# The four sums of w_up blocks of each pair: adding DMAs from POOL's queue in place of VectorE additions

## The chip, the cores and the metric

One core of a Trainium2 chip runs the whole kernel as one program. The metric is device time in microseconds, the median of several runs of the same program. The kernel before took 1988.49 us (median of 3 runs, 1988.19 to 1991.27).

## The reference

The kernel computes one layer of a decoder trunk on x of 1024 tokens by 1024 features in float32: a first sub-layer with four token mixers and a gated merge, and then the MLP, with which this change deals:

```python
h = rms_norm(x, g_mlp[l]) * (1.0 + sc2) + sh2
x = x + gt2 * (jnp.square(jax.nn.relu(h @ w_up[l])) @ w_down[l])
```

w_up is 1024 x 4096 and w_down is 4096 x 1024, both float32.

## The kernel before

Each float32 product is made of three float32r products on TensorE: operands are split in a high part (ScalarE, `ACT.Copy` to float32r) and a low part (VectorE, the full value minus the high part), and `split_product` multiplies high by high, high by low and low by high.

The last stage, `stage_close`, works through w_up in 16 pairs b of two 128-column tiles. Pairs 0 and 1 are multiplied plainly. For each pair b from 2 to 15 (`PLAIN` is 2, `NB` is 16) the 2 x 2 block product (two column tiles by two halves of the contraction, against two token halves) is made of seven products instead of eight, named P1 to P7, by a Strassen-Winograd scheme. One product is 12 matmuls of 128x128 by 128x512. On TensorE the order is P1, P6, P5, P7 of a pair (`FIRST_PART`) and then P2, P3, P4 (`SECOND_PART`) of the pair before it.

Each product has a weight operand of 128 x 4 x 128. Four of them (P1, P2, P7, P4) begin as blocks a11, a12, a21, a22 of w_up, which SP loads by DMA (`load_unit`, L980, 256 KB each, four per pair by `load_ups`, in the order P7, P2, P1, P4) into ten `tl_unit` buffers. The other operands are sums, made by VectorE in `sum_units`:

- sum 1 (L1542), the operand of P5: s1 = a21 + a22, in `tl_unit_sum1`
- sum 2 (L1545), of P6: s2 = s1 - a11, in `tl_unit_sum2`
- sum 3 (L1548), of P7: a11 - a21, in the buffer of a21
- sum 4 (L1553), of P3: a12 - s2, in the buffer of a11, once P1's operand has been split

Each operand is then split into a slot, one of six: `split_slot` (ScalarE, L1152, "hi" below) and `low_slot` (VectorE, L1558, "lo" below). A slot is written again once the product six places earlier is done. On the token side, `difference` (L1603 to L1622) makes four operands `tl_t_full` once, before pair 2.

The orders of the engines are written out by hand. VectorE does in its turn for pair b: lo P2(b-1); combine 5 and 4 of b-2 (L1650, L1647), which add products for the output quadrants; lo P3(b-1), lo P4(b-1); combine 1 of b (L1635); four additions of `sum_hidden(b-2)` (L1662 to L1667); sums 1, 2, 3 of b+1; lo P1, lo P6 of b+1; sum 4; lo P5, lo P7 of b+1; combine 2 and 3 of b (L1641, L1644). ScalarE does: hi P2(b-1); relu and square of two quadrants of b-2 (L1196, L1198), the first of which waits for combine 5; hi P3, P4 of b-1; a copy of P1's product (L1208); relu and square of one quadrant; hi P1, P6, P5, P7 of b+1; relu and square of one more. SP does: `load_ups(b+1)`, whose loads of P1 and P4 wait for lo P3 and lo P4 of b-1 (their buffers), and then `store_hidden(b-2)`, three stores of 256, 512 and 1024 KB (L988, L991, L993). GpSimd (POOL) has nothing to do in this stretch.

Of the kernel before, what the change touches and what calls it, by code (L numbers as in the profile page):

```python
# [675 lines left out]
def stage_close(nc, k, dense, w_br, x, w_out, w_up, w_down, out):  # L676
# [9 lines left out]
    with ExitStack() as ctx:  # L686

        def at(name, kb, shape, dt=F32):
# [171 lines left out]

        SUMS = {P5: 1, P6: 2, P7: 3, P3: 4}

# [64 lines left out]
        def _(sp):  # L927
# [34 lines left out]
            def load_unit(kind, b, key):  # L962
# [153 lines left out]
        def _(act):  # L1116
# [61 lines left out]
            def finish(b, f, h):  # L1178
# [323 lines left out]
        def _(dve):  # L1502
# [30 lines left out]

            def sum_units(b, n):

                a11, a12, a21, a22 = (unit[unit_of("up", b, (p,))] for p in (P1, P2, P7, P4))
                s1, s2 = unit_sum
                step = 4 * (b - PLAIN) + n
                if n == 1:
                    for p in (P7, P4, P1):  # L1540
                        wait_unit(dve, "up", b, (p,))
                    nc.vector.tensor_tensor(s1[:, :, :], a21[:, :, :], a22[:, :, :], ALU.add).then_inc(unit_summed, 1)  # L1542
                elif n == 2:
                    dve.wait_ge(unit_summed, step - 1)
                    nc.vector.tensor_tensor(s2[:, :, :], s1[:, :, :], a11[:, :, :], ALU.subtract).then_inc(unit_summed, 1)  # L1545
                elif n == 3:
                    dve.wait_ge(unit_summed, step - 2)
                    nc.vector.tensor_tensor(a21[:, :, :], a11[:, :, :], a21[:, :, :], ALU.subtract).then_inc(unit_summed, 1)  # L1548
                else:
                    wait_unit(dve, "up", b, (P2,))  # L1550
                    dve.wait_ge(unit_summed, step - 1)
                    dve.wait_ge(slot_lo_ready, PLACE["up", b, (P1,)] + 1)
                    nc.vector.tensor_tensor(a11[:, :, :], a12[:, :, :], s2[:, :, :], ALU.subtract).then_inc(unit_summed, 1)  # L1553

            def low_slot(kind, b, key):
# [34 lines left out]
            def difference(n):  # L1590
# [10 lines left out]
                if n > 2:  # L1601
                    dve.wait_ge(t_step, n - 1)
                if n == 1:  # L1603
                    dve.wait_ge(h_lo_ready, TT)
                    dve.wait_ge(out_done, NH * TT)
                    nc.vector.tensor_tensor(t1, high(12), high(11), ALU.subtract).then_inc(t_step, 1)
                elif n == 2:
                    nc.vector.tensor_tensor(t2, low(12), low(11), ALU.subtract).then_inc(t_step, 1)
                elif n == 3:
                    nc.vector.tensor_tensor(t1, t1, t2, ALU.add).then_inc(t_step, 1)  # L1610
                elif n == 4:
                    nc.vector.tensor_tensor(t2, high(22), t1, ALU.subtract).then_inc(t_step, 1)
# [219 lines left out]
            for b in range(PLAIN, NB + 1):  # L1832
# [11 lines left out]
                if b + 1 < NB:  # L1844
                    for n in (1, 2, 3):
# [1250 lines left out]
```

## Time and profile before

| | |
|---|---|
| median of 3 runs | 1988.49 us |
| the profiled execution | 1990.35 us |
| its span, from first to last instruction | 1988.6 us |
| PE busy | 1927.7 us, 97% |
| DVE busy | 1191.7 us, 60% |
| ACT busy | 831.3 us, 42% |
| POOL busy | 227.2 us, 11% |
| mean granted TensorE clock | 0.992 of full speed |
| pairs 2 to 15 (P1 of pair 2 to P4 of pair 15) | about 1403 to 1678 us of the span |

The profile is of one execution. Times in it are from the start of the span. DMA shares are the mean busy share of the core's 16 DMA engines. Matmuls are pipelined, so a matmul of 0.39 us begins every 0.23 us.

### The profile page before, as it was taken

To read this page: it belongs to the slowest core of one execution; us is meant where nothing else is said; L and a number is where in the kernel's file an instruction comes from. 1 tells how busy PE (TensorE), PEld (TensorE's weight loads), DVE (VectorE), ACT (ScalarE), POOL (GpSimd) and SP (SyncE) were. 2 spreads that over 40 slices of the span, in tenths; PEclk is the share of its full clock that TensorE was granted. 3 is DMA by queue.
4 is the path that set the end of the run, shared out by engine and by line. 5 is a ranking of instruction groups with operands and counts; after the bars stand their busy time and mean duration, and the time that the engine had idled before them with its cause. 6 is when DMAs were issued, how large, how long until landed. Compare 5 with 4: busy or idle time off the path is not lost. (4 is left out here: it accounts for less than half of the span.)

```text
span 1988.6 us, 24178 instructions
## 1 busy us (share of the span) xinstructions
PE 1927.7 (97%) x9224; PEld 1551.3 (78%) x9224; DVE 1191.7 (60%) x1555; ACT 831.3 (42%) x1314; POOL 227.2 (11%) x136
## 2 busy tenths in 40 slices
PE   5999999999999999998999999999999999999999
PEld 4787888878766667876788788788788887888887
DVE  6545757101256666727657478667766765678855
ACT  5411111223466633164656255333455445444443
POOL 0121121211121225212101000000000000000000
PEclk9999999999999999999999999999999999999999
DMA  8345554323311242244122576501353546963343
GB/s 268 109 142 152 154 164 133 100 86 111 129 56 48 64 166 67 94 175 161 51 87 71 167 259 221 190 11 39 110 164 128 170 149 217 318 201 108 98 118 101
DMA packets 229004, 266.24 MB, mean 134 GB/s; under 512 B 12010, under 2 KB 157546, under 8 KB 228890
## 3 DMA queue, kind: packets, MB, share of 16 engines
q1 hardware_dynamic: 228720, 264.63, 42.0%
q8 instruction: 74, 1.21, 0.3%
q14 instruction: 40, 0.33, 0.1%
q10 hardware_dynamic: 170, 0.07, 0.0%
HBM read 187.46 MB, written 77.20 MB: 133 GB/s over the span
## 5 line engine op out<-in xcount | busy, mean ns | idle before, releaser
L663 PE MATMUL dn_ps<-h_hi,dn_hi 128*128 128x512 f32 (+1 forms) x1120 | 453.5, 405 | 16.0 <-ACT dn_out L156 5.1
L665 PE MATMUL dn_ps<-h_hi,dn_lo 128*128 128x512 f32 (+1 forms) x1120 | 440.2, 393 | 0.0
L664 PE MATMUL dn_ps<-h_lo,dn_hi 128*128 128x512 f32 (+1 forms) x1120 | 439.9, 393 | 0.0
L663 PEld LDWEIGHTS dn_ps<-h_hi,dn_hi 128*128 128x128 f32 (+1 forms) x1120 | 210.9, 188 | 84.2 <-issue 33.7
L156 ACT ACTIVATE dn_out<-dn_ps 128x512 f32<-128x512 f32 (+1 forms) x138 | 81.7, 592 | 424.1 <-PE dn_ps L665 402.8
L139 POOL TENSOR_TENSOR dn_lo<-dn_raw,dn_hi 128x1024 fp32r<-128x1024 f32 (+1 forms) x69 | 172.3, 2498 | 663.8 <-ACT dn_hi L135 663.8
L665 PEld LDWEIGHTS dn_ps<-h_hi,dn_lo 128*128 128x128 f32 (+1 forms) x1120 | 210.5, 188 | 47.9
L664 PEld LDWEIGHTS dn_ps<-h_lo,dn_hi 128*128 128x128 f32 (+1 forms) x1120 | 210.9, 188 | 43.1 <-issue 1.2
L1227 ACT ACTIVATE tl_ring_hi<-tl_cell 128x512 fp32r<-128x512 f32 x112 | 70.6, 630 | 140.7 <-PE mg_ps_y L665 126.5
L664 PE MATMUL mg_ps_y<-tl_ring_lo,tl_ring_hi 128*128 128x512 f32 x320 | 124.6, 389 | 0.0
L663 PE MATMUL mg_ps_y<-tl_ring_hi,tl_ring_hi 128*128 128x512 f32 x320 | 124.6, 389 | 0.0
L665 PE MATMUL mg_ps_y<-tl_ring_hi,tl_ring_lo 128*128 128x512 f32 x320 | 124.6, 389 | 0.0
L1699 DVE TENSOR_TENSOR tl_ring_lo<-tl_cell,tl_ring_hi 128x512 fp32r<-128x512 f32 x112 | 77.3, 690 | 64.6 <-ACT tl_ring_hi L1227 63.8
L555 DVE SCALAR_TENSOR_TENSOR ada_sum<-ada,cols,ada_sum 128x256 f32<-128x256 f32 (+1 forms) x140 | 105.7, 755 | 4.7
L1558 DVE TENSOR_TENSOR tl_slot_lo<-tl_unit,tl_slot_hi 128x512 fp32r<-128x512 f32 x78 | 52.2, 689 | 60.5 <-ACT tl_slot_hi L1152 60.5
L1694 DVE TENSOR_TENSOR tl_ring_lo<-tl_raw_hidden,tl_ring_hi 128x512 fp32r<-128x512 f32 x112 | 76.8, 686 | 12.6 <-ACT tl_ring_hi L1217 12.3
L1217 ACT ACTIVATE tl_ring_hi<-tl_raw_hidden 128x512 fp32r<-128x512 f32 x112 | 69.3, 619 | 21.2 <-DMA tl_raw_hidden<-hidden 21.1
L135 ACT ACTIVATE dn_hi<-dn_raw 128x1024 fp32r<-128x1024 f32 (+1 forms) x71 | 73.8, 1041 | 6.8 <-DMA dn_raw<-w_in_dram 6.8
L665 PE MATMUL mg_ps_y<-tl_t_hi,tl_slot_lo 128*128 128x512 f32 x196 | 76.3, 389 | 0.0
L664 PE MATMUL mg_ps_y<-tl_t_lo,tl_slot_hi 128*128 128x512 f32 x196 | 76.3, 389 | 0.0
L663 PE MATMUL mg_ps_y<-tl_t_hi,tl_slot_hi 128*128 128x512 f32 x196 | 76.3, 389 | 0.0
L561 DVE TENSOR_TENSOR mod<-ps_m,cols 128x2 f32<-128x2 f32 x24 | 3.5, 158 | 117.3 <-PE ps_m L474 117.3
(420 smaller groups left out, 3719.1 us busy)
## 6 DMA issues: line engine op xcount, KB each, us to landing
dn_raw<-w_in_dram SPq DMA_DIRECT2D x70, 512.0 KB, 4.3
tl_raw_hidden<-hidden SPq DMA_DIRECT2D x112, 256.0 KB, 2.7
ada<-w_ada_dram SPq DMA_DIRECT2D x24, 1024.0 KB, 8.0
proj<-dn_out SPq DMA_DIRECT2D x72, 256.0 KB, 2.3
logits<-dn_out SPq DMA_DIRECT2D x64, 256.0 KB, 2.3
tl_unit<-w_up_dram SPq DMA_DIRECT2D x64, 256.0 KB, 3.2
hidden<-tl_hidden_sum SPq DMA_DIRECT2D x16, 1024.0 KB, 4.9
tl_cell<-w_down_dram SPq DMA_DIRECT2D x64, 256.0 KB, 5.1
```

The source lines that it names most:

```text
L135: self.nc.scalar.activation(self.hi_at(j), self.raw_at(j), ACT.Copy).then_inc(self.hi_ready, 1)
L139: self.nc.gpsimd.tensor_tensor(self.lo_at(j), self.raw_at(j), self.hi_at(j).bitcast(F32), ALU.subtract).then_inc(self.lo_ready, 1)
L156: self.nc.scalar.activation(self.out[0:width, h, :], self.ps[0:width, h, :], ACT.Copy).then_inc(self.copied, 1)
L555: ins = nc.vector.scalar_tensor_tensor(out=total, in0=part, scalar=ck, in1=total, op0=ALU.mult, op1=ALU.add)
L663: nc.tensor.matmul(out, w_hi[:, t, :], x_hi[:, t, :], start=begin, stop=False, skip_group_check=reopened)
L664: nc.tensor.matmul(out, w_hi[:, t, :], x_lo[:, t, :], start=False, stop=False, skip_group_check=reopened)
L665: mm = nc.tensor.matmul(out, w_lo[:, t, :], x_hi[:, t, :], start=False, stop=end, skip_group_check=reopened)
L1217: nc.scalar.activation(ring_hi[2 * n % 9][:, :], raw_hidden[n % 3][:, :], ACT.Copy).then_inc(ring_hi_ready, 1)
L1227: nc.scalar.activation(ring_hi[(2 * n + 1) % 9][:, :], cell(w, t)[:, :], ACT.Copy).then_inc(ring_hi_ready, 1)
L1558: nc.vector.tensor_tensor(slot_lo[slot(j)][:, :, :], unit_at(kind, b, key), slot_hi[slot(j)][:, :, :].bitcast(F32), ALU.subtract).then_inc ...
L1694: nc.vector.tensor_tensor(ring_lo[r][:, :], raw_hidden[n % 3][:, :], ring_hi[r][:, :].bitcast(F32), ALU.subtract).then_inc(ring_lo_ready, 1)
L1699: nc.vector.tensor_tensor(ring_lo[r][:, :], own[:, :], ring_hi[r][:, :].bitcast(F32), ALU.subtract).then_inc(ring_lo_ready, 1)
```

## The change

The four sums of each pair from 2 to 15 are taken off VectorE. POOL issues four adding DMAs (`accum_op=ALU.add`, SBUF to SBUF, 256 KB each) per pair, in the order P5, P7, P6, P3, each waiting for what it reads:

- P5: `tl_unit_sum1`, into which SP has loaded a21, plus a22
- P7: the buffer of a21, plus a11
- P6: `tl_unit_sum2`, into which SP has loaded a11, plus `tl_unit_sum1`, after the addition for P5
- P3: the buffer of a11, into which SP has loaded a12, plus `tl_unit_sum2`, after the addition for P6

A DMA here only adds, so signs are turned: `difference` makes negated operands (three of its nine instructions become scalar_tensor_tensor), and the relu of two of the three combined quadrants gets scale -1. SP loads three more blocks of 256 KB per pair (`load_sum` twice, `load_again` once). `load_ups(b+1)` now starts with `load_again(b)` and `load_sum(b+1, 0)` and ends with `load_sum(b+1, 1)`, and `load_ups(3)` comes inside the loop, no longer directly behind `load_ups(2)`.

```diff
@@ sync
+            def load_again(b):
+                sp.wait_ge(slot_lo_ready, PLACE["up", b, (P1,)] + 1)
+                sp.wait_ge(third_ready[b % 2], 16 * (b // 2))
+                sp.dma_start(unit[unit_of("up", b, (P1,))][:, :, :], up_block(b, P2)).then_inc(again_in[b % 2], 16)
+
+            def load_sum(b, n):
+                if b == PLAIN:
+                    sp.wait_ge(slot_lo_ready, PLACE["plain", 1, (0, n)] + 1)
+                elif n == 0:
+                    sp.wait_ge(slot_lo_ready, PLACE["up", b - 1, (P5,)] + 1)
+                    sp.wait_ge(sum_ready[1], 16 * nth(b - 1))
+                else:
+                    sp.wait_ge(slot_lo_ready, PLACE["up", b - 1, (P6,)] + 1)
+                    sp.wait_ge(fourth_ready, 16 * nth(b - 1))
+                sp.dma_start(unit_sum[n][:, :, :], up_block(b, P7 if n == 0 else P1)).then_inc(sum_in[n], 16)
+
             def load_ups(b):
+                if b > PLAIN:
+                    load_again(b - 1)
+                load_sum(b, 0)
                 for p in (P7, P2, P1, P4):
                     load_unit("up", b, (p,))
+                load_sum(b, 1)
...
             load_ups(PLAIN)
-            load_ups(PLAIN + 1)
             for b in range(PLAIN, NB):
-                if b >= PLAIN + 1 and b + 1 < NB:
+                if b + 1 < NB:
                     load_ups(b + 1)
+                else:
+                    load_again(NB - 1)
                 store_hidden(b - PLAIN)
@@ scalar
-                if kind == "up" and key[0] in SUMS:
-                    act.wait_ge(unit_summed, 4 * (b - PLAIN) + SUMS[key[0]])
+                if kind == "up" and key[0] in (P5, P6, P7, P3):
+                    wait_sum(act, b, key[0])
...
-                        nc.scalar.activation(own, own, ACT.Relu).then_inc(clipped[q], 1)
+                        nc.scalar.activation(own, own, ACT.Relu, scale=1.0 if q == 1 else -1.0).then_inc(clipped[q], 1)
@@ gpsimd
+            def add_block(b, p):
+                if p == P5:
+                    pool.wait_ge(sum_in[0], 16 * nth(b))
+                    wait_unit(pool, "up", b, (P4,))
+                    nc.gpsimd.dma_start(flat(unit_sum[0][:, :, :]), flat(unit[unit_of("up", b, (P4,))][:, :, :]), accum_op=ALU.add).then_inc(sum_ready[0], 16)
+                elif p == P7:
+                    wait_unit(pool, "up", b, (P7,))
+                    wait_unit(pool, "up", b, (P1,))
+                    nc.gpsimd.dma_start(flat(unit[unit_of("up", b, (P7,))][:, :, :]), flat(unit[unit_of("up", b, (P1,))][:, :, :]),
+                                        accum_op=ALU.add).then_inc(third_ready[b % 2], 16)
+                elif p == P6:
+                    pool.wait_ge(sum_in[1], 16 * nth(b))
+                    pool.wait_ge(sum_ready[0], 16 * nth(b))
+                    nc.gpsimd.dma_start(flat(unit_sum[1][:, :, :]), flat(unit_sum[0][:, :, :]), accum_op=ALU.add).then_inc(sum_ready[1], 16)
+                else:
+                    pool.wait_ge(again_in[b % 2], 16 * (b // 2))
+                    pool.wait_ge(sum_ready[1], 16 * nth(b))
+                    nc.gpsimd.dma_start(flat(unit[unit_of("up", b, (P1,))][:, :, :]), flat(unit_sum[1][:, :, :]), accum_op=ALU.add).then_inc(fourth_ready, 16)
+
             dense.lower(pool, FROM + HALVES)
+            for b in range(PLAIN, NB):
+                for p in (P5, P7, P6, P3):
+                    add_block(b, p)
@@ vector
-                    for n in (1, 2, 3):
-                        sum_units(b + 1, n)
-                    for p in (P1, P6):
-                        low_slot("up", b + 1, (p,))
-                    sum_units(b + 1, 4)
-                    for p in (P5, P7):
+                    for p in FIRST_PART:
                         low_slot("up", b + 1, (p,))
```

## Rows read from the trace of the kernel before

**Rows 1.** Busy time by stretch: us, busy (instructions) per engine, PEclk, DMA share, GB/s.
```profile
1400.00:1500.00 100.00, 95.54 (x412) 78.57 (x411) 68.76 (x102) 45.31 (x76) 0.00 (x0) 0.97 0.41 132
1500.00:1600.00 100.00, 100.00 (x443) 82.82 (x442) 66.70 (x105) 50.38 (x87) 0.00 (x0) 1.00 0.47 149
```
**Rows 2.** Who waited for whom, 1400 to 1680 us: total us, times, longest.
```profile
ACT tl_slot_hi L1152 <- DVE tl_unit_sum L1545: 32.0, 13, 5.9
...
PEld mg_ps_y L663 <- DVE tl_slot_lo L1558: 7.1, 2, 4.9
```
**Rows 3.** The chain that ended last, in order of time, before P1(3): start, us.
```profile
1416.13 0.69 DVE tl_unit_sum L1542
...
1418.14 0.61 DVE tl_slot_lo L1558
1418.80 0.80 PE mg_ps_y L663
1419.59 0.43 PE mg_ps_y L664
```
**Rows 4.** VectorE's groups of instructions, 1180 to 1680 us: busy us, mean ns.
```profile
L1542 DVE TENSOR_TENSOR tl_unit_sum<-tl_unit,tl_unit 128x512 f32<-128x512 f32 x14 | 9.6, 685 | 0.3 <-DMA tl_unit<-w_up_dram 0.3
...
L1618 DVE TENSOR_TENSOR tl_t_full<-tl_t_full,tl_h_lo 128x2048 f32<-128x2048 f32 x1 | 2.3, 2292 | 0.0
```
**Rows 5.** The same view of the whole program, one scalar_tensor_tensor of this size.
```profile
L2708 DVE SCALAR_TENSOR_TENSOR gl_pre<-gl_pre,gl_mag 128x2048 f32<-128x2048 f32 x1 | 2.2, 2228 | 0.0
```
**Rows 6.** Timeline (start, us), TensorE's first weight loads of P6(10) and P6(11).
```profile
1557.07 0.19 PEld L663 LDWEIGHTS dn_ps<-tl_t_hi,tl_slot_hi 128*128 128x128 f32 x1
...
1576.11 0.19 PEld L663 LDWEIGHTS mg_ps_y<-tl_t_hi,tl_slot_hi 128*128 128x128 f32 x1
```
**Rows 7.** Timeline, VectorE: lo P3+P4(9), lo P6(11), combine 2+3(10), lo P2(10), combine 5(9).
```profile
1558.52 1.29 DVE L1558 TENSOR_TENSOR tl_slot_lo<-tl_unit,tl_slot_hi 128x512 fp32r<-128x512 f32 x2 [2.47 <-ACT tl_slot_hi L1152]
...
1565.88 0.69 DVE L1558 TENSOR_TENSOR tl_slot_lo<-tl_unit_sum,tl_slot_hi 128x512 fp32r<-128x512 f32 x1
...
1569.64 0.68 DVE L1641 TENSOR_TENSOR tl_square<-tl_first_product,mg_ps_y 128x512 f32<-128x512 f32 x1
1570.36 0.69 DVE L1644 TENSOR_TENSOR tl_square<-tl_square,mg_ps_y 128x512 f32<-128x512 f32 x1
1571.75 0.69 DVE L1558 TENSOR_TENSOR tl_slot_lo<-tl_unit,tl_slot_hi 128x512 fp32r<-128x512 f32 x1 [0.71 <-ACT tl_slot_hi L1152]
1573.81 0.69 DVE L1650 TENSOR_TENSOR tl_square<-tl_first_product,mg_ps_y 128x512 f32<-128x512 f32 x1 [1.36 <-PE mg_ps_y L665]
```
**Rows 8.** Timeline, ScalarE: hi P1(11), hi P2(10), relu after combine 5(9), hi P3+P4(10).
```profile
1562.31 0.63 ACT L1152 ACTIVATE tl_slot_hi<-tl_unit 128x512 fp32r<-128x512 f32 x1 [1.64 <-DMA tl_unit<-w_up_dram]
...
1571.09 0.63 ACT L1152 ACTIVATE tl_slot_hi<-tl_unit 128x512 fp32r<-128x512 f32 x1 [0.94 <-PE mg_ps_y L665]
1574.53 0.63 ACT L1196 ACTIVATE tl_square<-tl_square 128x512 f32<-128x512 f32 x1 [2.81 <-DVE tl_square L1650]
...
1576.92 1.13 ACT L1152 ACTIVATE tl_slot_hi<-tl_unit 128x512 fp32r<-128x512 f32 x2
```
**Rows 9.** Timeline, SP's queue: loads of P1 and P4(11), then the 1024 KB store.
```profile
1559.24 0.97 SPq L980 DMA_DIRECT2D tl_unit<-w_up_dram  x2
...
1563.46 0.36 SPq L993 DMA_DIRECT2D hidden<-tl_hidden_sum  x1
```
**Rows 10.** Busy time by short stretches of this turn, columns as in rows 1.
```profile
1557.00:1560.00 3.00, 3.00 (x14) 2.46 (x14) 1.29 (x2) 2.97 (x6) 0.00 (x0) 1.00 0.00 0
...
1562.00:1564.00 2.00, 2.00 (x10) 1.65 (x10) 1.97 (x4) 0.63 (x1) 0.00 (x0) 1.00 1.07 394
...
1566.00:1568.00 2.00, 2.00 (x11) 1.65 (x10) 1.77 (x3) 0.28 (x1) 0.00 (x0) 1.00 1.00 273
```
**Rows 11.** Line L980's loads of 256 KB within 1550 to 1566 us.
```profile
DMA to landing us min/median/max: 2.8/3.1/5.1
```
**Rows 12.** The loads of `tl_unit` (L980, 256 KB), whole program.
```profile
DMA to landing us min/median/max: 2.8/3.2/9.3
```
**Rows 13.** DMA issues by line, whole program: KB each, median us from issue to landing.
```profile
proj<-dn_out SPq DMA_DIRECT2D x72, 256.0 KB, 2.3
```

More of the change, by code:

```diff
@@ L752, in stage_close @@
         combined = sems(nc, ctx, *(f"tl_combined{n}" for n in range(1, 6)))
+        sum_in = sems(nc, ctx, "tl_sum_in1", "tl_sum_in2")
+        sum_ready = sems(nc, ctx, "tl_sum_ready1", "tl_sum_ready2")
+        again_in = sems(nc, ctx, "tl_again_in0", "tl_again_in1")
+        third_ready = sems(nc, ctx, "tl_third_ready0", "tl_third_ready1")
+        fourth_ready, = sems(nc, ctx, "tl_fourth_ready")
         clipped = sems(nc, ctx, *(f"tl_clipped{q}" for q in range(4)))
@@ L859, in wait_used, with wait_sum, up_block @@
                 eng.wait_ge(up_done, up_count(b, key[0]))
-        SUMS = {P5: 1, P6: 2, P7: 3, P3: 4}
+        def wait_sum(eng, b, p):
+            if p == P5:
+                eng.wait_ge(sum_ready[0], 16 * nth(b))
+            elif p == P6:
+                eng.wait_ge(sum_ready[1], 16 * nth(b))
+            elif p == P7:
+                eng.wait_ge(third_ready[b % 2], 16 * (b // 2))
+            else:
+                eng.wait_ge(fourth_ready, 16 * nth(b))
+        def up_block(b, p):
+            f, kh = {P1: (0, 0), P2: (0, 1), P7: (1, 0), P4: (1, 1)}[p]
+            column = (b * BF + f) * P
+            return w_up[0].rearrange("(t p) n -> p t n", p=P)[:, 4 * kh:4 * kh + 4, column:column + P]
         def unit_at(kind, b, key):
@@ L1335, in _ @@
         def _(pool):
+            def add_block(b, p):
+                if p == P5:
+                    pool.wait_ge(sum_in[0], 16 * nth(b))
+                    wait_unit(pool, "up", b, (P4,))
+                    nc.gpsimd.dma_start(flat(unit_sum[0][:, :, :]), flat(unit[unit_of("up", b, (P4,))][:, :, :]), accum_op=ALU.add).then_inc(sum_ready[0], 16)
+                elif p == P7:
+                    wait_unit(pool, "up", b, (P7,))
+                    wait_unit(pool, "up", b, (P1,))
+                    nc.gpsimd.dma_start(flat(unit[unit_of("up", b, (P7,))][:, :, :]), flat(unit[unit_of("up", b, (P1,))][:, :, :]),
+                                        accum_op=ALU.add).then_inc(third_ready[b % 2], 16)
+                elif p == P6:
+                    pool.wait_ge(sum_in[1], 16 * nth(b))
+                    pool.wait_ge(sum_ready[0], 16 * nth(b))
+                    nc.gpsimd.dma_start(flat(unit_sum[1][:, :, :]), flat(unit_sum[0][:, :, :]), accum_op=ALU.add).then_inc(sum_ready[1], 16)
+                else:
+                    pool.wait_ge(again_in[b % 2], 16 * (b // 2))
+                    pool.wait_ge(sum_ready[1], 16 * nth(b))
+                    nc.gpsimd.dma_start(flat(unit[unit_of("up", b, (P1,))][:, :, :]), flat(unit_sum[1][:, :, :]), accum_op=ALU.add).then_inc(fourth_ready, 16)
             dense.lower(pool, FROM + HALVES)
+            for b in range(PLAIN, NB):
+                for p in (P5, P7, P6, P3):
+                    add_block(b, p)
         @block.tensor
@@ L1532, in scale_rows @@
                 nc.vector.tensor_tensor(raw_at(t), raw_at(t), gain1[:, :], ALU.mult).then_inc(scaled, 1)
[L1534 to L1553, printed above, removed]
             def low_slot(kind, b, key):
@@ L1602, in difference, with minus @@
                     dve.wait_ge(t_step, n - 1)
+                def minus(out, a, b):
+                    return nc.vector.scalar_tensor_tensor(out=out, in0=a, scalar=-1.0, in1=b, op0=ALU.mult, op1=ALU.subtract)
                 if n == 1:
@@ L1605, in difference @@
                     dve.wait_ge(out_done, NH * TT)
-                    nc.vector.tensor_tensor(t1, high(12), high(11), ALU.subtract).then_inc(t_step, 1)
+                    nc.vector.tensor_tensor(t1, high(11), high(12), ALU.subtract).then_inc(t_step, 1)
                 elif n == 2:
-                    nc.vector.tensor_tensor(t2, low(12), low(11), ALU.subtract).then_inc(t_step, 1)
+                    nc.vector.tensor_tensor(t2, low(11), low(12), ALU.subtract).then_inc(t_step, 1)
                 elif n == 3:
@@ L1611, in difference @@
                 elif n == 4:
-                    nc.vector.tensor_tensor(t2, high(22), t1, ALU.subtract).then_inc(t_step, 1)
+                    minus(t2, t1, high(22)).then_inc(t_step, 1)
                 elif n == 5:
-                    nc.vector.tensor_tensor(t2, t2, low(22), ALU.add).then_inc(t_step, 1)
+                    nc.vector.tensor_tensor(t2, t2, low(22), ALU.subtract).then_inc(t_step, 1)
                 elif n == 6:
-                    nc.vector.tensor_tensor(t3, t2, high(11), ALU.subtract).then_inc(t_step, 1)
+                    minus(t3, t2, high(11)).then_inc(t_step, 1)
                 elif n == 7:
@@ L1619, in difference @@
                 elif n == 8:
-                    nc.vector.tensor_tensor(t4, high(21), t2, ALU.subtract).then_inc(t_step, 1)
+                    minus(t4, t2, high(21)).then_inc(t_step, 1)
                 else:
-                    nc.vector.tensor_tensor(t4, t4, low(21), ALU.add).then_inc(t_step, 1)
+                    nc.vector.tensor_tensor(t4, t4, low(21), ALU.subtract).then_inc(t_step, 1)
             def low_difference(i):
@@ L1821, in _ @@
             low_difference(1)
-            for n in (1, 2, 3):
-                sum_units(PLAIN, n)
             for p in (P1, P6):
@@ L1826, in _ @@
             low_difference(2)
-            sum_units(PLAIN, 4)
             for p in (P5, P7):
@@ L1844, in _ @@
                 if b + 1 < NB:
-                    for n in (1, 2, 3):
-                        sum_units(b + 1, n)
-                    for p in (P1, P6):
-                        low_slot("up", b + 1, (p,))
-                    sum_units(b + 1, 4)
-                    for p in (P5, P7):
+                    for p in FIRST_PART:
                         low_slot("up", b + 1, (p,))
```

## The prediction

> **What bounds the kernel now.** I read the busy time by stretch first. In pairs 2 to 15 TensorE is busy all the time once the stage runs evenly, while VectorE is busy 67% and POOL not at all [rows 1]. So work taken off VectorE is worth nothing by itself; it counts only where TensorE waits for VectorE. The waits say where: ScalarE waits for sum 2 in 13 turns, 32.0 us in all, and TensorE only twice, 7.1 us in all, for lo parts [rows 2]. The larger of these, 4.9 us, lies ahead of P1(3), and the chain there runs through sums 1 to 3, which stand before lo P1(3) in VectorE's order [rows 3]. After that gap a matmul is issued every 0.43 us instead of 0.23, for 12 matmuls (the lower of the two clocks), 2.4 us more.
>
> A turn (P6 of one pair to P6 of the next) takes 1576.11 - 1557.07 = 19.04 us [rows 6]. lo P6(11) begins at 1565.88, ends 0.69 later [rows 7], and TensorE wants it at 1576.11: 9.5 us of slack. That slack is what the change draws on.
>
> **What is removed.** 4 x 14 = 56 additions of 0.685 us [rows 4], 38 us of VectorE. They lie beside TensorE's work, but for the three ahead of P1(3): from 1416.13 to lo P1(3), which the chain has from 1418.14 (it began at 1418.06), 1.9 us. P1(3) starts 1.9 us earlier; that is all the gain that I count. If the shorter gap also spared the 12 slow matmuls, it would be 2.4 more.
>
> **What costs nothing.** Three of the nine differences become scalar_tensor_tensor; one of that size takes 2.2 us, a tensor_tensor 2.3 [rows 4, 5]. The relu with scale -1 is the same instruction. SP issues 3 more loads per pair, each about 0.5 us of its queue (two take 0.97 [rows 9]); `load_again` and `load_sum(.,0)` go ahead of loads that wait some us for their buffers anyway, and `load_sum(.,1)` goes behind P4's load, so it pushes only the three stores of `store_hidden`, by 0.5 us. The last of these leaves at 1563.46 [rows 9], and the additions that wait for it come a turn later. POOL is idle [rows 1]; nothing else is queued behind its waits.
>
> **What is added: a chain of DMAs.** A sum was an instruction of 0.69 us on the spot. Now P6's operand needs the load of P4, then the adding DMA for P5, then the adding DMA for P6, one after the other. Let X be the time from the wait that lets one adding DMA go to its landing. The operand of P6(11) is then ready 2X after P4(11) has landed (1559.84 + 3.07 = 1562.9), at 1562.9 + 2X. With X = 5.1 that is 1573.1, its lo is done by 1574.5, and TensorE wants it at 1576.1. A look at one turn says that it fits. It doesn't, because ScalarE and VectorE work in a fixed order: hi P6(11) blocks ScalarE, lo P6(11) blocks VectorE, and behind them stand the instructions that let the next pair's P4 buffer go. I follow this ring from lo P4 to lo P4:
>
> - lo P4(9) starts at 1559.12 (second of the two from 1558.52, 1.29 - 0.69 = 0.60 later [rows 7]); SP issues P4(11) at 1559.84 (0.60 after the first of the two [rows 9]): 0.72
> - the load, issue to the hi that waits for it, as for P1(11), 1559.24 to 1562.31 [rows 8, 9]: 3.07
> - the adding DMAs of P5 and P6: 2X
> - hi P6 to lo P6, as for P2(10), 1571.09 to 1571.75 [rows 7, 8]: 0.66
> - VectorE from lo P6 over lo P5, lo P7, combine 2, combine 3, lo P2 to combine 5: five steps of 0.60 and one of 0.72 (1569.64 to 1570.36 [rows 7]): 3.72
> - combine 5 to hi P3, over relu, square, relu, square, 1573.81 to 1576.92 [rows 7, 8]: 3.11; to lo P3, as hi to lo, 0.65; to lo P4, 0.60
>
> The sum is 12.53 + 2X per turn. It fits in 19.04 if X is at most 3.26 us. Above that, each turn lasts 2X - 6.51 us longer.
>
> **X from both sides.** The trace shows no DMA of POOL's and none that adds. Lower end: a store of 256 KB lands in 2.3 us [rows 13], a load in 3.1 [rows 11]. Upper end: the slowest load of this size took 9.3 [rows 12]. Nearest is the load in the same stretch when the engines are full: 5.1 us [rows 11]. That is the value I take, because the adds start just there: P5's at 1562.9, half a microsecond before the 1024 KB store is issued, and the 16 engines are at 1.07 and 1.00 from 1562 to 1568, after 0.00 up to 1560 [rows 10]. An adding DMA must also read two blocks to write one, P7's add goes in between, and three loads more come per turn.
>
> The Trainium skill (DMA: Bandwidth & Descriptors, Anatomy of one DMA — SWDGE (gpsimd) path) gives a fit for a DMA issued by GpSimd, 2.0 us plus bytes over 436 GB/s. For 256 KB that is an estimate of 2.6 us, and 3.2 us if the bytes are counted twice for the two reads; both stay below the 3.26 of the ring, so by this page the change would cost nothing, which is the first rival below.
>
> **The sum.** With X = 5.1 a turn is 22.7 us, 3.69 more. From P6(3) to P6(15) there are 12 turns: 44.3. Less the 1.9 at P1(3): +42.4. Against the profiled execution's 1990.35 us (span 1988.6) this is 2032.8; that execution lies 1.9 above the median of 1988.49, and on the median it is 2030.9. I say 2031. Stalls of 3.7 us per turn may let the clock fall as they did after the gap of 4.9; at most 2.4 us of slower matmuls per turn, which fit in the new idle time (19.04 + 2.4 is below 22.7), so they don't count.
>
> **Rivals.**
>
> Quick adds: X at most 3.26. The ring closes within TensorE's turn, nobody waits, and only the gain ahead of P1(3) is left: 1988.49 - 1.9 = 1986.6, or 1984.2 with the 12 matmuls. For it: adds move no byte of HBM, and small stores land in 2.3 us. Against it: the full engines, the second read, a queue that no row shows. This is the rival on the other side of no change; it decides at X = 3.26 and costs nothing from there down.
>
> Crowded adds: the 1024 KB store, three loads and three adds share the engines, and X is 7.5, toward the 9.3 of rows 12. A turn is 27.5 us, 8.5 more; 12 turns less 1.9 give +100, and pairs 2 and 3 start late as well, since `load_ups(3)` now waits for lo P5(2): 2089 to 2105. With X = 9.3 it would be 12 x 12.1 - 1.9 = +143, 2132.
>
> Delay taken up: ScalarE's and VectorE's fixed orders don't carry the delay round because other waits in them (2.47 before lo P3, 1.36 before combine 5 [rows 7]) take it up. Then only the slack of one look counts, 9.5 us, and at X = 5.1 nothing is lost: 1986.6. Those waits are inside the ring and are already left out of its 12.53, so I give it little.
>
> **How the numbers follow.** A measurement of this kernel can tell about 0.2% from no change, 4 us. The forecast, the ring with X between 3.3 and 6.5: 0.52, of which 0.03 lies within 4 us. Crowded adds, above 6.5: 0.18, all slower. Quick adds: 0.25, of which 0.06 is faster by over 4 us (the clock's 2.4 on top of the 1.9) and 0.19 within. Delay taken up: 0.05, within. Slower 0.67, same 0.27, faster 0.06. The range goes from the quick end, 1984, to X = 7.7, 2105; what is left out is mostly the rest toward 9.3. It is wide upward since each microsecond of X costs 24.
>
> **What the profile after would show.** TensorE waiting for lo P6 (tl_slot_lo) once per turn, about 3.7 us, 12 times; the start of P6 from pair to pair 22.7 apart instead of 19.04; ScalarE waiting for an adding DMA before hi P6 in each turn; adds landing 5 us after issue, with the engines full; P1(3) about 1.9 earlier. VectorE's busy time down by 38 us. A turn of 19.04 with ScalarE waiting only a little would show X below 3.3. A wait before another operand, P7's or P3's, or before an addition of `sum_hidden` would prove the ring wrong even if the time came out right.

## The result, and the profile after

| | before | after |
|---|---|---|
| median | 1988.34 us (4 runs) | 2053.04 us (4 runs) |
| the profiled execution | 1990.35 us | 2051.88 us |
| its span | 1988.6 us | 2050.1 us |
| mean granted TensorE clock | 0.992 | 0.980 |

The ratio is 1.032, 95% interval 1.0291 to 1.0349. The forecast was 2031 us, 42.7 more than the 1988.34 of this table; it became 64.7 more.

From the page of after: busy time of each engine, its share of the span, and instructions.

```profile
PE 1949.7 (95%) x9224; PEld 1563.5 (76%) x9224; DVE 1154.1 (56%) x1499; ACT 827.5 (40%) x1314; POOL 276.5 (13%) x192
```

VectorE has 37.6 us less to do, as forecast (38), and the kernel is slower. Busy time by stretch, columns as in [rows 1]:

```profile
1400.00:1500.00 100.00, 83.22 (x322) 66.45 (x321) 44.30 (x66) 36.17 (x63) 14.01 (x16) 0.88 0.77 197
1500.00:1600.00 100.00, 86.25 (x356) 69.67 (x355) 42.75 (x69) 37.93 (x68) 14.02 (x16) 0.93 0.75 197
```

In [rows 1] TensorE was busy all the time from 1500 to 1600. It now idles 14% of it, at a granted clock of 0.93, and the DMA engines went from 0.47 to 0.75. Who waits for whom, 1400 to 1745 us of after (columns as in [rows 2]):

```profile
DVE tl_slot_lo L1601 <- ACT tl_slot_hi L1193: 179.8, 28, 13.2
ACT tl_slot_hi L1193 <- DMA tl_unit_sum<-tl_unit_sum: 150.3, 13, 13.3
POOL tl_unit_sum L1382 <- DMA tl_unit<-w_up_dram: 145.4, 13, 13.2
POOL tl_unit_sum L1391 <- DMA tl_unit_sum<-tl_unit: 61.2, 13, 6.8
...
PE dn_ps L663 <- ACT tl_square L1234: 26.7, 6, 6.4
```

Where ScalarE waited 32.0 us for sum 2 in 13 turns [rows 2], it waits 150.3 us for P6's adding DMA. That DMA waits for P5's (61.2), and P5's for the load of P4 (145.4). Together with P4's load, which waits for lo P4, the first four rows are the ring. How long the adding DMAs and their neighbours took in after (whole program; KB each, median us from issue to landing):

```profile
tl_unit<-w_up_dram SPq DMA_DIRECT2D x78, 256.0 KB, 3.5
...
tl_unit_sum<-tl_unit POOLq DMA_DIRECT2D x14, 256.0 KB, 6.0
tl_unit<-tl_unit POOLq DMA_DIRECT2D x14, 256.0 KB, 7.3
tl_unit_sum<-tl_unit_sum POOLq DMA_DIRECT2D x14, 256.0 KB, 3.9
tl_unit<-tl_unit_sum POOLq DMA_DIRECT2D x14, 256.0 KB, 4.3
```

In this order the adds are those of P5, P7, P6 and P3. One turn in the timelines (start, us; what the engine waited for in brackets). POOL: the adds of P5, P7, P6 of one pair.

```profile
1624.22 0.86 POOL L1382 DMA_DIRECT2D tl_unit_sum<-tl_unit  x1 [11.21 <-DMA tl_unit<-w_up_dram]
1624.87 1.12 POOL L1386 DMA_DIRECT2D tl_unit<-tl_unit  x1
1631.39 0.87 POOL L1391 DMA_DIRECT2D tl_unit_sum<-tl_unit_sum  x1 [5.40 <-DMA tl_unit_sum<-tl_unit]
```

ScalarE: hi P6+P5 of one pair, hi P3+P4, then hi P6+P5 of the next pair and the relu of quadrant 0.

```profile
1610.97 1.15 ACT L1193 ACTIVATE tl_slot_hi<-tl_unit_sum 128x512 fp32r<-128x512 f32 x2 [11.21 <-DMA tl_unit_sum<-tl_unit_sum]
...
1618.47 1.14 ACT L1193 ACTIVATE tl_slot_hi<-tl_unit 128x512 fp32r<-128x512 f32 x2
...
1635.32 1.15 ACT L1193 ACTIVATE tl_slot_hi<-tl_unit_sum 128x512 fp32r<-128x512 f32 x2 [11.85 <-DMA tl_unit_sum<-tl_unit_sum]
...
1636.90 0.58 ACT L1234 ACTIVATE tl_square<-dn_ps 128x512 f32<-128x512 f32 x1
```

VectorE: lo P6+P5, combine 5, lo P3+P4.

```profile
1611.63 1.29 DVE L1601 TENSOR_TENSOR tl_slot_lo<-tl_unit_sum,tl_slot_hi 128x512 fp32r<-128x512 f32 x2 [10.15 <-ACT tl_slot_hi L1193]
...
1615.37 0.68 DVE L1696 TENSOR_TENSOR tl_square<-tl_first_product,mg_ps_y 128x512 f32<-128x512 f32 x1
...
1619.12 1.29 DVE L1601 TENSOR_TENSOR tl_slot_lo<-tl_unit,tl_slot_hi 128x512 fp32r<-128x512 f32 x2 [2.47 <-ACT tl_slot_hi L1193]
```

Follow the ring from 1610.97: lo P6 0.66 later, combine 5 after 3.74, hi P3 3.10, lo P3 0.65, lo P4 0.60 (1619.72), P5's add at 1624.22 after 4.50, P6's add 7.17 later, hi P6 3.93 later: 24.35 us in this turn. The forecast had 0.66 + 3.72 + 3.11 + 0.65 + 0.60 + 3.79 + 5.1 + 5.1 = 22.73.

TensorE's first weight loads of P1 in three turns of after:

```profile
1563.81 0.19 PEld L663 LDWEIGHTS mg_ps_y<-tl_h_hi,tl_slot_hi 128*128 128x128 f32 x1 [1.12 <-DVE tl_slot_lo L1601]
...
1589.51 0.28 PEld L663 LDWEIGHTS dn_ps<-tl_h_hi,tl_slot_hi 128*128 128x128 f32 x1 [6.77 <-DVE tl_slot_lo L1601]
...
1637.59 0.29 PEld L663 LDWEIGHTS dn_ps<-tl_h_hi,tl_slot_hi 128*128 128x128 f32 x1 [5.45 <-DVE tl_slot_lo L1601]
```

TensorE stops once per turn, but before P1 (its token operand is `tl_h`, P6's is `tl_t`), and not before P6. The row names lo parts; P1's had long been done (begun at 1623.51). What ends it is the relu of quadrant 0, which empties the PSUM bank that P1 is to write: it starts at 1636.90, takes 0.58, and P1 starts 0.11 after its end, at 1637.59. So it is in the other two turns shown (relu's end at 1563.69 and 1589.40). The relu stands right behind hi P6, P5 and P7 in ScalarE's order. From P1 of pair 4 (1444.10) to P1 of pair 15 (1710.40) there are 11 turns, 22.7 to 25.7 us long, 24.2 in the mean, against 19.04.

The whole difference, within the two profiled executions: the first weight load behind pair 15 (of `tl_ring_hi`) came at 1678.87 before and comes at 1741.22, 62.4 later. P1(3) starts 4.6 us earlier (1414.22 against 1418.80); the turn from P1(3) to P1(4) gives back 8.6 (29.9 against 21.3); 11 turns of 5.17 are 56.9; the last stretch adds 1.5.

### The profile page after: what moved, and what is told of

It reads as the page before. It is cut to its first block and busy times, and to the rows that moved or that the text cites. A ratio compares the mean times of both kernels' runs of the same rounds, so it can differ in the third digit from the quotient of the medians.

```text
span 2050.1 us, 24288 instructions
## 1 busy us (share of the span) xinstructions
PE 1949.7 (95%) x9224; PEld 1563.5 (76%) x9224; DVE 1154.1 (56%) x1499; ACT 827.5 (40%) x1314; POOL 276.5 (13%) x192
## 5 line engine op out<-in xcount | busy, mean ns | idle before, releaser
L1601 DVE TENSOR_TENSOR tl_slot_lo<-tl_unit_sum,tl_slot_hi 128x512 fp32r<-128x512 f32 x28 | 18.2, 689 | 146.0 <-ACT tl_slot_hi L1193 146.0
L663 PE MATMUL mg_ps_y<-tl_h_hi,tl_slot_hi 128*128 128x512 f32 x160 | 65.7, 410 | 17.1 <-ACT tl_square L1234 12.7
L1193 ACT ACTIVATE tl_slot_hi<-tl_unit_sum 128x512 fp32r<-128x512 f32 x28 | 16.2, 622 | 151.8 <-DMA tl_unit_sum<-tl_unit_sum 151.8
L1258 ACT ACTIVATE tl_ring_hi<-tl_raw_hidden 128x512 fp32r<-128x512 f32 x112 | 69.2, 618 | 19.5 <-DMA tl_raw_hidden<-hidden 19.3
```

Of the source, the lines that this page charges most:

```text
L663: nc.tensor.matmul(out, w_hi[:, t, :], x_hi[:, t, :], start=begin, stop=False, skip_group_check=reopened)
L1258: nc.scalar.activation(ring_hi[2 * n % 9][:, :], raw_hidden[n % 3][:, :], ACT.Copy).then_inc(ring_hi_ready, 1)
L1601: nc.vector.tensor_tensor(slot_lo[slot(j)][:, :, :], unit_at(kind, b, key), slot_hi[slot(j)][:, :, :].bitcast(F32), ALU.subtract).then_inc ...
```

## The experiments

### One add in the chain instead of two

```diff
                 elif p == P6:
                     pool.wait_ge(sum_in[1], 16 * nth(b))
-                    pool.wait_ge(sum_ready[0], 16 * nth(b))
-                    nc.gpsimd.dma_start(flat(unit_sum[1][:, :, :]), flat(unit_sum[0][:, :, :]), accum_op=ALU.add)
+                    nc.gpsimd.dma_start(flat(unit_sum[1][:, :, :]), flat(unit[unit_of("up", b, (P4,))][:, :, :]), accum_op=ALU.add)
```

> P6's adding DMA takes a22 from P4's buffer and doesn't wait for P5's add, so that one add stands in the chain instead of two; P6's operand, and with it P3's, is another value than the kernel needs. All 56 adds and all loads are still made. Ring theory: in the turn of 24.3 us of the changed kernel the two adds take 7.2 + 3.9 us. With one, started together with P5's and P7's and so on full engines, 7 to 8 us: a turn of 20.2 to 21.2, and a total of 1988 + 12 x (1.2 to 2.2) - 2, about 2000 to 2012. Rival, the adds cost by their sheer traffic (engines full, every load later) or by POOL's queue, not by standing one behind the other: the total stays within 10 us of the changed kernel's 2053.

Measured: 2033.25 us (ratio 1.0226, 1.0211 to 1.0241). POOL's queue in one turn, and the landings of 1440 to 1700 us:

```profile
1611.61 0.86 POOL L1382 DMA_DIRECT2D tl_unit_sum<-tl_unit  x1 [10.57 <-DMA tl_unit<-w_up_dram]
1612.26 1.12 POOL L1386 DMA_DIRECT2D tl_unit<-tl_unit  x1
1612.80 1.48 POOL L1390 DMA_DIRECT2D tl_unit_sum<-tl_unit  x1
```
```profile
tl_unit_sum<-tl_unit POOLq DMA_DIRECT2D x22, 256.0 KB, 7.7
```

It saves 20 us. The expected 2000 to 2012 is missed, and so is the rival, within 10 us of 2053. The reason can be read. P6's add no longer waits for P5's, but it starts 1.2 us behind it in POOL's queue, at the moment when the engines are fullest, and lands after 7.9 us (median of its own 14; the 7.7 of the row above is of P5's and P6's adds together) instead of 3.9. From P5's add to hi P6 it is 1611.61 to 1620.67, 9.06 us, where after has 7.17 + 3.93 = 11.10. The 13.25 of the other steps plus 9.06 make 22.3; the mean turn, P1 to P1, is 22.7. So the ring holds, and one add costs in it nearly what two in a row cost: in a row, the second starts only when the crowd has passed.

### The stores behind P6's add

```diff
                 if b + 1 < NB:
                     load_ups(b + 1)
+                    sp.wait_ge(sum_ready[1], 16 * nth(b + 1))
                 else:
                     load_again(NB - 1)
                 store_hidden(b - PLAIN)
```

> SP waits for P6's add of pair b+1 before it issues the three stores (1792 KB) of pair b-2; all is computed. Contention theory: P5's add lands in 6.0 us and P7's in 7.3, against 3.9 and 4.3 for P6's and P3's, because the stores are issued just then; moved away, P5's add should land in 4 to 5 us, P7's in 5 to 5.5, and the turn falls from 24.3 to 22 to 22.8: 2025 to 2036. Rival, P5's and P7's adds are slow because of each other and of the three loads: the turn stays at 23.8 to 24.3, 2047 to 2053. If the later stores hold up the sums of hidden instead, VectorE waits at its first addition of hidden and the total is above 2053.

Measured: 2033.45 us (1.0233, 1.0216 to 1.025), within the expected 2025 to 2036. Landings of 1440 to 1700 us, and one of its waits:

```profile
tl_unit<-w_up_dram SPq DMA_DIRECT2D x56, 256.0 KB, 5.4
...
tl_unit_sum<-tl_unit POOLq DMA_DIRECT2D x11, 256.0 KB, 3.3
...
tl_unit_sum<-tl_unit_sum POOLq DMA_DIRECT2D x11, 256.0 KB, 3.3
```
```profile
DVE tl_square L1688 <- DMA hidden<-tl_square: 14.2, 12, 1.5
```

With no stores beside it, P5's add lands in 3.3 us, where after has 6.5 in this stretch. P7's lands in 4.2, where after has 7.4. So the stores were what made them slow. From P5's add over P6's to hi P6 it is now 7.3 us instead of 11.1. But the ring is only 2 us shorter (22.1 in the turn read; the mean turn is 22.5), because the stores now meet the loads (3.5 became 5.4), and the fixed part grew: from hi P6 to lo P3 9.3 instead of 8.15, since combine 2 waits for the late store of its buffer, and from lo P3 to P5's add 5.5 instead of 5.1.

### Plain copies in place of adds

```diff
-  ..., accum_op=ALU.add).then_inc(...)
+  ...).then_inc(...)
```

> The four DMAs of POOL copy instead of adding, with the same operands, waits and bytes written; the sums are not made. If reading two blocks for one written is what makes an add slow, the copies land 1 us or more sooner (P6's 3.9 falls to 2.9 or less) and the turn falls by 2 us or more, total 2028 or less. If the price is that of POOL's queue and of the full engines, landings stay within 0.4 us and the total within 10 us of 2053.

Measured: 2028.49 us in two runs (1.0203, 1.0182 to 1.0223), the turn 22.2. That is half a microsecond above the 2028 that was expected at most, with the turn and P6's landing as expected. Landings of 1440 to 1700 us:

```profile
tl_unit<-tl_unit_sum POOLq DMA_DIRECT2D x12, 256.0 KB, 2.4
...
tl_unit_sum<-tl_unit POOLq DMA_DIRECT2D x11, 256.0 KB, 5.6
tl_unit<-tl_unit POOLq DMA_DIRECT2D x11, 256.0 KB, 6.1
tl_unit_sum<-tl_unit_sum POOLq DMA_DIRECT2D x11, 256.0 KB, 2.6
```

The addition itself costs 1.3 us for P6's (3.9 to 2.6) and 1.9 for P3's (4.3 to 2.4), where the engines are not full, and 0.9 and 1.3 on full ones (P5's 6.5 to 5.6, P7's 7.4 to 6.1; all medians of the same stretch). From P5's to hi P6 it is 9.1 us (1632.10 to 1641.21) instead of 11.1, 2.0 per turn, which over 12 turns is the 24 us. The other 40 of the 65 are there with copies too: they belong to a DMA in this place, whatever it does with the bytes. With the 13.25 of the other steps the 9.1 us make 22.4, the ring again.

### The chain moved off the ring

s1 is built from a load of a22 and an add of a21 from P7's buffer, so that no add waits for P4's load.

```diff
-                sp.dma_start(unit_sum[n][:, :, :], up_block(b, P7 if n == 0 else P1))...
+                sp.dma_start(unit_sum[n][:, :, :], up_block(b, P4 if n == 0 else P1))...
@@ load_ups
-                for p in (P7, P2, P1, P4):
-                    load_unit("up", b, (p,))
-                load_sum(b, 1)
+                load_unit("up", b, (P7,))
+                load_sum(b, 1)
+                for p in (P2, P1, P4):
+                    load_unit("up", b, (p,))
@@ gpsimd: P5's add reads P7's buffer, P7's add waits for P5's
-                for p in (P5, P7, P6, P3):
+                for p in (P5, P6, P7, P3):
```

> All is computed. s1 is begun by a load of a22 and P5's add takes a21 from P7's buffer, which is loaded a turn before P4's; POOL adds in the order P5, P6, P7, P3, and SP loads a11 for s2 ahead of P2, P1 and P4. The chain of two adds then hangs on no load that waits for lo P3 or lo P4. Ring theory: only P7's add is left in the ring, 10.7 + X, with X at 7.3 us 18.0, less than TensorE's 19.04: no waits in the turns, a total of 1984 to 1992. Rival, the adds cost by their traffic: 2030 or more. In between, if SP's and POOL's own order has become the ring (P7's block is now loaded behind P3's add): up to 2015, with ScalarE waiting before hi P6.

Measured: 2017.24 us (1.0145, 1.013 to 1.016), the turn 21.15. Less than half of the loss is left, but not none. The expected 1984 to 1992 is missed; nearest came the case in between (up to 2015), and ScalarE does wait before hi P6, 4.7 us per turn. POOL's queue, the adds of P3, P5, P6, P7, P3:

```profile
1614.51 0.86 POOL L1396 DMA_DIRECT2D tl_unit<-tl_unit_sum  x1 [9.59 <-DMA tl_unit<-w_up_dram]
1616.46 0.86 POOL L1383 DMA_DIRECT2D tl_unit_sum<-tl_unit  x1 [1.09 <-DMA tl_unit<-w_up_dram]
1621.50 0.88 POOL L1392 DMA_DIRECT2D tl_unit_sum<-tl_unit_sum  x1 [4.18 <-DMA tl_unit_sum<-w_up_dram]
1624.59 0.87 POOL L1387 DMA_DIRECT2D tl_unit<-tl_unit  x1 [2.20 <-DMA tl_unit<-w_up_dram]
1636.03 0.86 POOL L1396 DMA_DIRECT2D tl_unit<-tl_unit_sum  x1 [10.57 <-DMA tl_unit<-w_up_dram]
```

SP's queue: the load over P1's operand, the second sum's load, and the first of these again.

```profile
1611.25 0.37 SPq L1005 DMA_DIRECT2D tl_unit<-w_up_dram  x1
...
1617.89 0.37 SPq L1016 DMA_DIRECT2D tl_unit_sum<-w_up_dram  x1
...
1632.59 0.37 SPq L1005 DMA_DIRECT2D tl_unit<-w_up_dram  x1
```

The ring through two adds is gone and another has taken its place, all in two queues: load at 1611.25, P3's add 3.26 later, the second sum's load 3.38, then P1's load behind it in SP's queue and P7's add 6.70 (1624.59), P7's landing and the load again 8.00: 21.3 us, where the mean turn is 21.15. It comes with this order of the two queues, and with landings of 7.2 us (medians of P7's and P6's adds, 1440 to 1700 us).

### The same, with the 1024 KB store held back

```diff
                 sp.wait_ge(hidden_summed, 4 * (b + 1))
+                if behind is not None:
+                    sp.wait_ge(third_ready[behind % 2], 16 * (behind // 2))
                 sp.dma_start(k.hidden[S1:S4 + 1, b]...
...
-                store_hidden(b - PLAIN)
+                store_hidden(b - PLAIN, b + 1 if b + 1 < NB else None)
```

> The early chain (2017 us, turns of 21.2) with one more change: the 1024 KB store of pair b-2 waits until P7's add of pair b+1 has landed. All is computed. In the early chain the ring has moved to SP and POOL: load_again waits for P7's add (8.0 us with the stores beside it), 3.3 to P3's add, 3.4 to the load of a11 behind it, 1.5 to P1's load, 4.6 to its landing, and P7's add again, 21.3 in all. Theory: P7's add falls to 4.5 to 6 and P6's to 4 to 5.5, the loop to 17.8 to 19.3, so TensorE's 19.04 is (nearly) the bound again: 1986 to 1995. Rival, contention with the two smaller stores and the loads keeps P7's add at 7 or more: 2005 or more.

Measured: 2022.89 us (1.0183, 1.0165 to 1.02), slower than without the wait, the turn 21.9; the expected 1986 to 1995 is missed, and the time is in the rival's range, 2005 or more, though not for the rival's reason. Landings of 1440 to 1700 us:

```profile
tl_unit<-w_up_dram SPq DMA_DIRECT2D x56, 256.0 KB, 5.8
...
tl_unit_sum<-w_up_dram SPq DMA_DIRECT2D x22, 256.0 KB, 5.4
...
tl_unit<-tl_unit POOLq DMA_DIRECT2D x12, 256.0 KB, 4.5
```

P7's add lands in 4.5 instead of 7.2, as meant. The store then leaves together with the loads behind it: those of `tl_unit` take 5.8 instead of 4.0 and those of the sums 5.4 instead of 3.4. There are loads in the ring as well as an add, so what one wins the others lose.

### The same as the early chain, in another order of the queues

```diff
@@ load_ups, against the early chain
-                load_unit("up", b, (P7,))
-                load_sum(b, 1)
-                for p in (P2, P1, P4):
-                    load_unit("up", b, (p,))
+                for p in (P7, P2, P1):
+                    load_unit("up", b, (p,))
+                load_sum(b, 1)
+                load_unit("up", b, (P4,))
@@ gpsimd
-                for p in (P5, P6, P7, P3):
+                for p in (P5, P7, P6, P3):
```

> e4_early_chain with another order in two queues and nothing else: SP loads a21, P2's block and P1's block ahead of the second sum's load (it was a21, second sum, P2, P1), and POOL adds for P5, P7, P6, P3 (it was P5, P6, P7, P3). All is computed. If e4's turn of 21.15 us was the circle through the two queues (P1's load, P7's add, the load over P1's operand, P3's add, the second sum's load, then P1's load again), it is cut here: P1's load and P7's add no longer stand behind the second sum's load. Left is the old ring with one adding DMA: free buffer to P1's load 0.7, the second sum's load behind it 0.5, its landing 3.6, P6's add 5 to 7.2, then 0.66 + 3.72 + 3.11 + 0.65, in all 17.9 to 20.1 us per turn, against TensorE's 19.04. So 1987 to 2003 us, and P6's add is issued 3 to 6 us after the second sum's load as in e4. Rival: it is the crowd on the DMA engines, not the order of the queues, that sets e4's time; then the turn stays at about 21 us and the time at 2010 to 2020.

Measured: 2028.31 us (1.0208, 1.0191 to 1.0226), slower than the order it replaces; both expectations are missed. POOL's queue in one turn:

```profile
1606.19 0.86 POOL L1383 DMA_DIRECT2D tl_unit_sum<-tl_unit  x1 [7.14 <-DMA tl_unit<-w_up_dram]
1611.33 0.88 POOL L1387 DMA_DIRECT2D tl_unit<-tl_unit  x1 [4.28 <-DMA tl_unit_sum<-tl_unit]
1611.89 1.22 POOL L1392 DMA_DIRECT2D tl_unit_sum<-tl_unit_sum  x1
```

The circle through the queues is cut, but the second sum's load now stands behind P1's load, and P1's load waits for lo P3: the old ring, with one load and one add. Lo P3 at 1604.96, the load at 1606.15, P6's add at 1611.89, 5.7 later where 3.6 was expected (in the next turn 6.6, for the load's own landing), as it stands behind P7's add, which waits for P5's landing. Its landing and hi P6 at 1618.58 take 6.7, and lo P3 comes 8.1 after that: 21.8. The ring's steps hold; the load's landing and the place in POOL's queue were put too low.

### Only the signs

P5's to P3's sums stay on VectorE as before; the difference operands, the relu's scale and the sums' signs are those of after.

```diff
-                    nc.vector.tensor_tensor(s2[:, :, :], s1[:, :, :], a11[:, :, :], ALU.subtract)
+                    nc.vector.tensor_tensor(s2[:, :, :], s1[:, :, :], a11[:, :, :], ALU.add)
...
-                        nc.scalar.activation(own, own, ACT.Relu)
+                        nc.scalar.activation(own, own, ACT.Relu, scale=1.0 if q == 1 else -1.0)
```

> The kernel before with the turned signs alone: negated token operands, relu with scale -1, and the four sums as additions on VectorE. No DMA is added or moved. Theory: instructions of the same length, so no difference, 1986 to 1991. Rival, the three scalar_tensor_tensor ahead of pair 2 or the scaled relu cost something: 1992 or more.

Measured: 1989.13 us (1.0003, 0.9993 to 1.0012). No difference, as expected: the signs cost nothing, as the prediction had it.

### The relu ahead of hi P6, P5 and P7

```diff
                 if b + 1 < NB:
-                    for p in FIRST_PART:
-                        split_slot("up", b + 1, (p,))
+                    split_slot("up", b + 1, (P1,))
                 if PLAIN < b < NB:
                     finish(b - 1, 0, 0)
+                if b + 1 < NB:
+                    for p in FIRST_PART[1:]:
+                        split_slot("up", b + 1, (p,))
```

> The changed kernel with one step moved: ScalarE does relu and square of the first quadrant ahead of hi P6, P5 and P7 instead of behind them. All is computed. In the changed kernel TensorE's wait ends at P1 of the next pair, released by this relu. Ring theory: the relu isn't between hi P6 and combine 5 on the longest way, so only the place of the wait moves, from P1 to P6, and the total stays within 6 us of 2053. Rival, TensorE's wait for this relu is the cost itself: the turn falls by the 1.2 us of relu and square or more, 2038 or less.

Measured: 2056.2 us (1.0344, 1.033 to 1.0358), no faster than after and within the expected 6 us of 2053. A first weight load of P6 in it:

```profile
1639.40 0.19 PEld L663 LDWEIGHTS dn_ps<-tl_t_hi,tl_slot_hi 128*128 128x128 f32 x1 [3.52 <-DVE tl_slot_lo L1603]
```

P1's bank is now free in time, and TensorE stops before P6 instead, for its lo part, where the prediction had put the stop. The turn is as long, 24.2. So the place of the stop is only where the late chain first meets TensorE; what sets the time is the ring.

### Two sums back on VectorE

Sums 1 and 2 are VectorE's again, in the place that they had; only P7's and P3's are made by adding DMAs. The two loads of `load_sum` are gone.

```diff
+            def sum_units(b):
+                ...
+                nc.vector.tensor_tensor(s1[:, :, :], a21[:, :, :], a22[:, :, :], ALU.add).then_inc(unit_summed, 1)
+                ...
+                nc.vector.tensor_tensor(s2[:, :, :], s1[:, :, :], a11[:, :, :], ALU.add).then_inc(unit_summed, 1)
@@ gpsimd
-                for p in (P5, P7, P6, P3):
+                for p in (P7, P3):
```

> Sums 1 and 2 (of P5 and P6) are made by VectorE again, sums 3 and 4 by POOL's adding DMAs as in the changed kernel; all is computed. Ring theory: from lo P4 to lo P4 by VectorE's sum 1, P7's add and hi P7 it is 12.5 + X with only one add beside the stores. X of 5 to 6.5 us keeps it at or below 19.04 and the total at 1985 to 1992; if P7's add still takes 7.3, a turn of 19.8 and a total of 1996 to 2000. Rival, any adding DMA in the stretch costs by its traffic: 2010 or more.

Measured: 1988.98 us (1.0002, 0.9992 to 1.0012), as expected. Waits of 1440 to 1700 us, and busy time from 1440 to 1640:

```profile
POOL tl_unit L1381 <- DVE tl_unit_sum L1596: 106.1, 11, 10.3
...
ACT tl_slot_hi L1191 <- DMA tl_unit<-tl_unit: 36.5, 11, 4.3
```
```profile
1440.00:1640.00 200.00, 200.00 (x884) 165.58 (x884) 123.68 (x193) 99.28 (x171) 18.94 (x22) 1.00 0.66 195
```

The whole loss is gone and TensorE is busy all the time again, with two adding DMAs per pair in the queue and the DMA engines at 0.66 instead of 0.47. ScalarE waits 3.3 us per turn for P7's add, and nobody pays for it: P7's add does stand in a closed path (lo P4, P4's load, sum 1, P7's add, hi P7 and on to lo P4), but it lands in 4.7 us here, and the expectation's 12.5 + 4.7 = 17.2 is below 19.04. It isn't faster than before either: the VectorE time that it frees was free time.

This run takes away traffic along with the chain, so by itself it doesn't tell the ring from the sheer load on the DMA engines. Busy share (1440 to 1640 us) times the mean turn is 0.66 x 19.04 = 12.6 us here and 0.75 x 24.2 = 18.2 in after. The copies do tell them apart: with them it is 0.64 x 22.2 = 14.2, not far from this run, and the turn is still 22.2, what the ring adds up to.

## Why the prediction was right, and where it was not

**The bound and the sign: right.** Work taken off VectorE was worth nothing (with two sums back on VectorE 16 us of its work are gone, 1191.7 to 1175.3, without any change of time). A DMA in the ring costs a turn, each turn. Quick adds did not happen, delay taken up did not either: the stop comes back in each of the 12 turns up to P1 of pair 15.

**The ring: right, and this is what the runs confirm best.** The steps that were there before kept their price: 0.66, 3.74, 3.10, 0.65 and 0.60 against 0.66, 3.72, 3.11, 0.65 and 0.60. In four changed kernels (one add, stores behind, copies, other order) the mean turn (22.7, 22.5, 22.2, 22.1) lies within 0.4 us of what the ring gives in one turn with their own landings (22.3, 22.1, 22.4, 21.8). What no run shows is whether all four adds can stay at a turn of 19.04 once the rings are cut: in the kernels with all of them the DMA engines are busy 17 to 19 us of a turn (share times turn, as above; 19.3 with the stores behind, 17.6 in the early chain), which would leave them at most 2 us idle, and both times that a store was held back the loads became slower.

**X, the mis-sized term.** The prediction counts X from the wait that lets an add go to its landing, and took 5.1 for both adds. In the turn shown P4's load is issued at 1620.4 and takes 3.2 us, and POOL issues P5's add 0.6 us after that landing. P5's add takes 6.6 us (median of all 6.0, longest 8.0), POOL issues P6's 0.6 us after it, and hi P6 begins 3.9 us after that. So X was 7.2 for P5's and 4.5 for P6's, 11.7 against 10.2. Two things were left out. The row that X was taken from, a load on full engines [rows 11], is counted from its issue and has no POOL in it. And one number was right for neither add: P5's goes into the full engines, and P6's starts when the store is through. The stretch of [rows 10] would have told them apart, had it been read 2 us further: before, the DMA share falls from 1.00 to 0.26 from 1568 to 1570, just where the prediction lets P6's add start. The busy time of after in the turn shown:

```profile
1624.00:1628.00 4.00, 4.00 (x19) 3.33 (x18) 0.20 (x1) 0.00 (x0) 1.77 (x2) 1.00 1.05 400
1628.00:1632.00 4.00, 4.00 (x20) 3.30 (x19) 0.00 (x0) 0.00 (x0) 0.61 (x1) 1.00 0.88 189
1632.00:1634.00 2.00, 0.56 (x3) 0.13 (x1) 0.00 (x0) 0.00 (x0) 0.26 (x1) 1.00 0.65 83
```

The crowded rival's mechanism is therefore there for P5's and P7's adds (6.0 and 7.3), while P6's was not crowded.

**The load of P4: right.** 0.72 to its issue and 3.2 to its landing, against 0.72 + 3.07. With X the three steps from lo P4 to hi P6 take 4.50 + 7.17 + 3.93 = 15.60 instead of 13.99, and the turn shown 24.35 instead of 22.73. The mean turn is 24.2: 11 turns of 1.5, 16 of the 20 us by which the forecast falls short between the two profiles (62.4 against 42.4).

**The start: right by 1.9, and then a cost not counted.** P1(3) starts 4.6 earlier, not 1.9. The wait before it went from 4.88 to 2.95, which is the 1.9. The other 2.6 is no gain of the change: P6(2) starts at 1403.15 instead of 1405.79, but this execution is already 2.6 ahead at a weight load of an earlier stage, which the change leaves as it was (1154.04 against 1156.65), and the other runs lie between 1151.4 and 1156.3 there. The next turn more than takes the gain back: P6(3) waits 4.60 and P1(4) 3.05, and the turn is 8.6 longer instead of 3.7.

**The place of the stop: wrong.** The prediction put it before P6. It followed the delay along VectorE and ScalarE and didn't ask which instruction behind hi P6 TensorE needs first. That is the relu of quadrant 0. It also said that a wait before another operand would prove the ring wrong. That was too strong: with the relu moved, the stop went to P6 and the time stayed. A ring fixes the length of a turn, not where the engine at the end of it stands still.

**The clock: right.** After the longer stops P1 takes 4.86 us instead of 2.7 (1589.51 to 1594.37; the granted clock of 1500 to 1600 is 0.93), and none of that lengthens the ring, as no step of it in the turn shown waits for TensorE. It takes up part of the idle time instead. The 12 stops before P1(4) to P1(15) are 1.1 to 6.8 us long, 3.7 in the mean; the turn is 5.2 longer, and the other 1.5 are slow matmuls. That the stops average the 3.7 us of the forecast is therefore an accident: there it was the whole lengthening of the turn.

**The range.** Twelve turns at X = 7.7 less 1.9 give 2093, not the 2105 that the prediction names as its upper end; the other 12 us are not worked out there (the late start that it allows the crowded rival would fit). The measured 2053 is below both.

**The rule of the Trainium skill.** Its fit (DMA: Bandwidth & Descriptors, Anatomy of one DMA — SWDGE (gpsimd) path) gave an estimate of 2.6 us for 256 KB. With engines that are not full the plain copies landed in 2.4 and 2.6, which agrees. For twice the bytes the estimate was 3.2, and that is what an add took at best: 3.2 for the fastest, 3.3 as the median of P5's and of P6's with the stores moved away. The result, no loss, still did not come: POOL's 0.6 us brings even 3.3 to 3.9, above the ring's 3.26, and beside the stores the adds took 6 to 7.

## What to carry to other kernels

Before an instruction of 0.7 us is replaced by a DMA, look for the closed path it stands in, over buffers that are given back and engines with a fixed order, and add up that path with the DMA's landing in it: slack at one place says nothing if the delay comes round. Read the price of each DMA from the busy share of the DMA engines in the very stretch in which it will start, and add the issuing engine's own 0.6 us. Sums whose closed path stays shorter than the turn with the landing in it (P7's here, 17.2 against 19.04, and P3's beside it) can go to DMAs at no cost, but there is no gain either where the freed engine had time to spare.

## What the runs showed of the hardware that I had not expected

- An adding DMA of 256 KB within SBUF costs 1.3 to 1.9 us more than a copy (3.9 and 4.3 against 2.6 and 2.4), on engines that are not full. The fastest of each landed in 3.2 and 2.3.
- Moving the stores didn't remove the crowd, it chose who stood in it: P5's add went from 6.5 to 3.3 and the loads from 3.5 to 5.4.
- POOL is held 0.86 us by an adding DMA (1.12 and 1.48 by a second and a third issued right behind it), 0.54 by a plain copy. Between the landing it waits for and its issue lie another 0.6 us. Three in a row start 1.2 us apart from first to last.
- The row of a weight load named the lo part as the releaser of a stop of 5.45 us, though it was the relu; the instruction that ended just before the stop did told it.
